# Fourier products as three rounded products, and latents' squares added up before their token sums

### Which function is being tuned?

```
u_f, q_lat, kv_lat, k_rope, gate_logits = split(h @ w_in)
f = real(fft2(u_f as (256 tokens, 4 groups, 128), over tokens and columns of a group))
q  = (q_lat  * rsqrt(mean(q_lat**2)  + eps) * q_norm)  @ w_q_up
kv = (kv_lat * rsqrt(mean(kv_lat**2) + eps) * kv_norm) @ w_kv_up
```

### What does the change do?

The Fourier operands become pairs of a rounded and a low part. `dft` is now the rounded part, made by ACT from `dft_raw` behind `mix_splits(14)`, and `dft_lo` the rest, made by DVE. `uf_hi` is made by ACT behind `mix_splits(15)`, `uf_lo` by DVE. `pf` is written rounded by ACT, and `pf_lo` by DVE from the bank, four tiles of 128 x 512, behind `mix_splits(20)` and `mix_splits(21)` and ahead of the rope turns. PE does three fp32r products where there was one fp32 product, and waits on `dft_split`, `u_split` and `pf_split`. The transfer of the matrices waits for the fourth unit of the mixing layer.

The squares of the latents are added by DVE: `lsq[:, 0]` takes up tiles 1 and 2, `lsq[:, 3]` takes up tile 4. These three additions stand in DVE's loop at u = 3, 4 and 6, each behind `mix_splits(u)` and ahead of the rope parts. PE then waits for `lat_summed` and does two products with the matrix of ones in place of five.

```
-            pool.wait_ge(tiles_read, SLOTS + PH["mix"].first)
-            pool.dma_start(dft[:], io["dft"]).then_inc(ld_dft, 16)
+            pool.wait_ge(unit_done, PH["mix"].first + SLOTS)
+            pool.dma_start(dft_raw[:], io["dft"]).then_inc(ld_dft, 16)
...
-            mix_splits(X_Q, 3)
+            mix_splits(X_Q)
+            act.wait_ge(ld_dft, 16)
+            nc.scalar.activation(dft[:], dft_raw[:], ACT.Copy).then_inc(dft_hi, 1)
+            mix_splits(X_Q + 1)
+            act.wait_ge(lat_ready, 5)
+            nc.scalar.activation(uf_hi[:], uf[:], ACT.Copy).then_inc(u_hi, 1)
+            mix_splits(X_Q + 2)
...
+            def sum_latents(u):
+
+                j = {3: 0, 4: 1, 6: 3}[u]
+                a = 3 * (j // 3)
+                dve.wait_ge(ls_sq, j + 2)
+                last = nc.vector.tensor_tensor(lsq[:, a, :], lsq[:, a, :], lsq[:, j + 1, :], ALU.add)
+                if u == 3:
+                    step(last)
+                else:
+                    last.then_inc(lat_summed, 1)
...
                 if u:
                     mix_splits(u)
+                if u in (3, 4, 6):
+                    sum_latents(u)
                 for part in ROPE_AT.get(u, ()):
                     rope_angles(part)
...
-            mix_splits(X_GA, X_K - X_GA)
+            mix_splits(X_GA, X_Q + 1 - X_GA)
+            dve.wait_ge(dft_hi, 1)
+            nc.vector.tensor_tensor(dft_lo[:], dft_raw[:], dft[:], ALU.subtract).then_inc(dft_split, 1)
+            mix_splits(X_Q + 1)
+            dve.wait_ge(u_hi, 1)
+            nc.vector.tensor_tensor(uf_lo[:], uf[:], uf_hi[:], ALU.subtract).then_inc(u_split, 1)
+            mix_splits(X_Q + 2)
...
             mix_splits(X_GB, 2)
+            for j in range(4):
+                dve.wait_ge(pf_ready, j + 1)
+                part = (slice(0, P), j // 2, slice(2 * (j % 2), 2 * (j % 2) + 2), slice(0, SEQ))
+                nc.vector.tensor_tensor(pf_lo[part], ps[4 + j][:, :].rearrange("p (g n) -> p g n", n=SEQ), pf[part], ALU.subtract).then_inc(pf_split, 1)
...
-                    for j in range(5):
-                        pe.wait_ge(ls_sq, j + 1)
-                        at_ = 0 if j < 3 else SEQ
-                        last = nc.tensor.matmul(ps[4][:, at_:at_ + SEQ], ones, lsq[:, j, :], start=j in (0, 3), stop=j in (2, 4))
+                    pe.wait_ge(lat_summed, 2)
+                    for j in range(2):
+                        last = nc.tensor.matmul(ps[4][:, j * SEQ:(j + 1) * SEQ], ones, lsq[:, 3 * j, :], start=True, stop=True)
...
-            pe.wait_ge(ld_dft, 16)
+            pe.wait_ge(dft_split, 1)
+            pe.wait_ge(u_split, 1)
...
-                    last = nc.tensor.matmul(ps[4 + j][:, (g % 2) * SEQ:(g % 2 + 1) * SEQ], uf[:, g, (j // 2) * P:(j // 2 + 1) * P], dft[:, 0, :], start=True, stop=True)
+                    out, tokens = ps[4 + j][:, (g % 2) * SEQ:(g % 2 + 1) * SEQ], slice((j // 2) * P, (j // 2 + 1) * P)
+                    nc.tensor.matmul(out, uf_hi[:, g, tokens], dft[:, 0, :], start=True, stop=False)
+                    nc.tensor.matmul(out, uf_hi[:, g, tokens], dft_lo[:, 0, :], start=False, stop=False)
+                    last = nc.tensor.matmul(out, uf_lo[:, g, tokens], dft[:, 0, :], start=False, stop=True)
...
-            pe.wait_ge(pf_ready, 4)
+            pe.wait_ge(pf_split, 4)
...
+                    nc.tensor.matmul(out, pf[:, c, g, part], dft[:, d_, :], start=c == 0 and f == 0, stop=False)
+                    nc.tensor.matmul(out, pf[:, c, g, part], dft_lo[:, d_, :], start=False, stop=False)
+                    last = nc.tensor.matmul(out, pf_lo[:, c, g, part], dft[:, d_, :], start=False, stop=c == 1 and f == 1)
```

More of the change, by code:

```diff
@@ L246, in build @@
         krot = new("krot", [P, SEQ])
+        uf_hi = at("uf_hi", [P, 4, SEQ], F32R, spot[0])
         lat = new("lat", [P, 5, SEQ])
+        uf_lo = at("uf_lo", [P, 4, SEQ], F32R, spot[0])
         uf = new("uf", [P, 4, SEQ])
-        dft = new("dft", [P, 5, SEQ])
+        dft = new("dft", [P, 5, SEQ], F32R)
         gates = new("gates", [P, 16, SEQ])
@@ L257, in build @@
         vt = new("vt", [P, 2, 512])
-        pf = new("pf", [P, 2, 4, SEQ])
+        dft_raw = at("dft_raw", [P, 5, SEQ], F32, spot[0])
+        pf = new("pf", [P, 2, 4, SEQ], F32R)
+        pf_lo = at("pf_lo", [P, 2, 4, SEQ], F32R, xb_at)
         rot = at("rot", [P, HEADS, SEQ], F32, ring_at)
@@ L261, in build @@
         fhi = new("fhi", [P, 4, SEQ], F32R)
+        dft_lo = at("dft_lo", [P, 5, SEQ], F32R, spot[0])
         flo = new("flo", [P, 4, SEQ], F32R)
@@ L318, in build @@
         own_hi, own_lo, scale_ready, mix_scaled, mix_shifted = (sem(n) for n in ("own_hi", "own_lo", "scale_ready", "mix_scaled", "mix_shifted"))
+        lat_summed = sem("lat_summed")
+        dft_hi, u_hi, dft_split, u_split, pf_split = (sem(n) for n in ("dft_hi", "u_hi", "dft_split", "u_split", "pf_split"))
         c_ready, b_tap, lo_added = sem("c_ready"), sem("b_tap"), sem("lo_added")
@@ L2529, in _ @@
                 mix_tile(u, None)
-            pe.wait_ge(pf_ready, 4)
+            pe.wait_ge(pf_split, 4)
             for g in range(4):
-                for c in range(2):
-                    nc.tensor.matmul(ps[4 + g][:, 0:SEQ], pf[:, c, g, 0:P], dft[:, 1 + c, :], start=c == 0, stop=False)
-                    last = nc.tensor.matmul(ps[4 + g][:, 0:SEQ], pf[:, c, g, P:2 * P], dft[:, 3 + c, :], start=False, stop=c == 1)
+                out = ps[4 + g][:, 0:SEQ]
+                for c, f in ((c, f) for c in range(2) for f in range(2)):
+                    part, d_ = slice(f * P, (f + 1) * P), 1 + 2 * f + c
+                    nc.tensor.matmul(out, pf[:, c, g, part], dft[:, d_, :], start=c == 0 and f == 0, stop=False)
+                    nc.tensor.matmul(out, pf[:, c, g, part], dft_lo[:, d_, :], start=False, stop=False)
+                    last = nc.tensor.matmul(out, pf_lo[:, c, g, part], dft[:, d_, :], start=False, stop=c == 1 and f == 1)
                 last.then_inc(four2, 1)
```

### What does the profiler show before the change?

One profiled execution on the slowest core, in us unless ns is written; L12 is line 12 of the kernel. 1 busy time (PEld: TensorE's weight loads), 2 busy tenths in 40 slices (PEclk: granted clock), 3 DMA queues, 4 the chain that ended last, 5 costly groups with the idle time before them and its releaser, 6 DMA issues.

```text
span 1266.5 us, 28548 instructions
## 1 busy us (share of the span) xinstructions
PE 1240.5 (98%) x10299; PEld 1199.0 (95%) x10299; DVE 993.2 (78%) x1822; ACT 696.8 (55%) x1144; POOL 53.8 (4%) x93
## 2 busy tenths in 40 slices
PE   8999999999999999999999999999999999999997
PEld 8998898999999999999998999998999999999986
DVE  6898569988978998998876887766787668877653
ACT  6876546655633544755554655554475566555542
POOL 0002000010011000000000000000000000000000
PEclk9999999999999999999999999999999999999999
DMA  7541225788878687588865366665455335666650
GB/s 274 154 130 35 85 68 167 261 272 274 299 273 275 214 303 236 171 299 271 291 220 169 96 210 184 183 218 177 138 179 188 117 118 183 197 184 182 217 183 34
DMA packets 64201, 244.71 MB, mean 193 GB/s; under 512 B 7136, under 2 KB 7424, under 8 KB 64128
## 3 DMA queue, kind: packets, MB, share of 16 engines
q1 hardware_dynamic: 53472, 204.77, 49.1%
q0 software_dynamic: 10656, 38.93, 10.1%
HBM read 242.63 MB, written 1.05 MB: 192 GB/s over the span
## 4 chain that ended last, share of the span: by engine, by line
PE 79%; DVE 3%; ACT 1%; issue 1%; ACTq 0%; DVEq 0%
PE ps L1902 19%; PE ps L1901 19%; PE ps L1903 19%; PE ps L2262 8%; PE ps L2263 4%; PE ps L1916 1%; PE ps L1922 1%; PE ps L1917 1%; PE ps L2462 1%; PE ps L2464 1%; PE ps L2463 1%; DVE wlo L421 1%; PE ps L2573 1%; PE ps L2319 1%; DVE xb L1504 0%
## 5 line engine op out<-in xcount | busy, mean ns | idle before, releaser
L414 ACT ACTIVATE whi<-raw 128x1024 fp32r<-128x1024 f32 (+1 forms) x360 | 400.2, 1113 | 293.2 <-PE ps L1903 171.8
L1901 PE MATMUL ps<-hhi,whi 128*128 128x258 f32 (+4 forms) x1944 | 554.7, 285 | 4.4 <-DVE hlo L1092 1.7
L1902 PE MATMUL ps<-hlo,whi 128*128 128x258 f32 (+4 forms) x1944 | 552.7, 284 | 0.0
L1903 PE MATMUL ps<-hhi,wlo 128*128 128x258 f32 (+4 forms) x1944 | 547.3, 282 | 0.0
L421 DVE TENSOR_TENSOR wlo<-raw,whi 128x1024 fp32r<-128x1024 f32 (+1 forms) x360 | 463.7, 1293 | 73.5 <-ACT whi L414 68.8
L1901 PEld LDWEIGHTS ps<-hhi,whi 128*128 128x128 f32 x1944 | 367.8, 189 | 7.1 <-DVE wlo L421 5.6
L1903 PEld LDWEIGHTS ps<-hhi,wlo 128*128 128x128 f32 x1944 | 369.2, 190 | 0.0
L1902 PEld LDWEIGHTS ps<-hlo,whi 128*128 128x128 f32 x1944 | 367.8, 189 | 0.3
L2262 PE MATMUL ps<-aboth,whi 128*128 128x512 f32 x462 | 161.8, 395 | 0.0
L2263 PE MATMUL ps<-aboth,wlo 128*128 128x256 f32 x462 | 129.4, 280 | 0.0
L2262 PEld LDWEIGHTS ps<-aboth,whi 128*128 128x128 f32 x462 | 86.7, 188 | 20.1
(11 more groups left out here) (442 smaller groups left out, 1545.6 us busy)
## 6 DMA issues: line engine op xcount, KB each, us to landing
raw<-in_w_up SPq DMA_DIRECT2D x176, 512.0 KB, 4.1
raw<-in_w_down SPq DMA_DIRECT2D x64, 704.0 KB, 4.2
ring<-in_ada_w POOLq DMA_DIRECT2D x72, 512.0 KB, 5.1
raw<-in_w_mix SPq DMA_DIRECT2D x48, 512.0 KB, 3.5
raw<-in_w_a_in SPq DMA_DIRECT2D x32, 512.0 KB, 3.7
raw<-in_w_b_cx SPq DMA_DIRECT2D x16, 512.0 KB, 4.8
raw<-in_w_a_out SPq DMA_DIRECT2D x8, 512.0 KB, 3.6
raw<-in_w_b_gate SPq DMA_DIRECT2D x8, 512.0 KB, 4.6
```

The lines of the kernel that those rows point to most:

```text
L414: nc.scalar.activation(whi[:, s, 0:blocks * P], raw[:, s, 0:blocks * P], ACT.Copy).then_inc(hi_split, 1)
L1901: nc.tensor.matmul(out, whi[:, s, w], rhi(k0 + k), start=first and k == 0, stop=False)
L1902: nc.tensor.matmul(out, whi[:, s, w], rlo(k0 + k), start=False, stop=False)
L1903: ins = nc.tensor.matmul(out, wlo[:, s, w], rhi(k0 + k), start=False, stop=last and k == blocks - 1)
```

### What were the times without the change?

| | |
|---|---|
| median of three runs | 1268.98 us (1268.36 to 1269.14) |
| the profiled execution's own time | 1268.2 us |
| its span, first to last instruction | 1266.5 us |
| PE busy | 1240.5 us, 98% |
| DVE busy | 993.2 us, 78% |
| ACT busy | 696.8 us, 55% |
| mean granted TensorE clock | 0.998 |

### What was predicted before the run?

The prediction took PE, busy 98% of the span, as the bound. It summed - 1.84 (Fourier products) + 3.7 (wait at the token sums) + 1.5 (lower clock) = + 3.36 onto 1268.98, giving 1272.3 us, range 1270.3 to 1274.4.

### Faster or slower?

Run time stayed within half a per cent, up by 0.33%.

The changed kernel takes 1273.24 us (median of 7 runs, 1272.58 to 1274.21), against 1268.98 for the kernel before on the same chip (7 runs, 1268.36 to 1269.62). The ratio is 1.0033, with a 95% interval of 1.0024 to 1.0042: slower by 4.3 us (3.0 to 5.3). The profiled execution takes 1273.14 us, 1271.4 of it span, and its mean granted clock is 0.993 (0.998 before).

What follows compares the result with a forecast made beforehand.

Steps and rivals of the forecast that it cites:

- The lateness of the sum: At the latents' token sums: PE waits 4.9 us for DVE's last addition, a loss of 3.7 us after saved products.
- The clock: Behind PE's wait at the token sums: products restart at the lower clock, costing 1.5 us (bounds 0 and 2.0).
- The clock holds: Rival, at the token sums: same wait but no cold restart, + 1.9 us, 1270.8 us; chance 0.22.
- The Fourier products: In Fourier stages one and two: three rounded products replace each plain one, gaining 0.62 and 1.22, together 1.84 us.
- The covers: Split operands' copies and subtractions on ACT and DVE fit idle gaps or finish before PE needs them: cost 0.
- stage two waits for `pf_lo`: Rival, at Fourier stage two: slower DVE subtractions from banks use up the cover; 1273.3 with one microsecond lost; chance 0.07.
- Sums ready in time: Rival, at the token sums: DVE's additions end before PE arrives, both halves gain, - 3.1 us, 1265.9 us; chance 0.05.

Runs made afterwards that it cites:

- busy_wait: The changed kernel with 17 idle products of 128 columns ahead of PE's wait on the additions: 1270.78 us, ratio 1.0013 to the kernel before.
- add_at_4: The changed kernel with DVE's second addition ahead of `mix_splits(4)` and the last right behind it: 1266.90 us, ratio 0.9987 to the kernel before.
- sums_behind_unit9: The changed kernel with PE's two token-sum products moved behind unit 9, DVE's order unchanged: 1267.29 us, ratio 0.9987 to the kernel before.
- fourier_only: The changed kernel's Fourier products, with the token sums as in the kernel before (five plain products): 1267.09 us, ratio 0.9983 to the kernel before.
- add_at_5: The changed kernel with the last addition behind `mix_splits(5)` instead of `mix_splits(6)`: 1269.32 us, ratio 1.0005 to the kernel before.

### Why was the prediction right, and where it was not?

**The lateness of the sum.** Right in place, cause and size. The prediction had the last addition behind the `wlo` of `mix_splits(6)` and PE waiting 4.9 us; the trace has this order and 4.9. With `busy_wait` to separate the terms, the wait less the saved products is 3.73 us, against the forecast's 3.7. `add_at_4` and `sums_behind_unit9`, which take away the lateness in two unlike ways, are both rid of the wait, so the cause is shown and not only read.

**The clock.** The mechanism was right, the term too small: 1.84 us where 1.5 stood. I had allowed that part of the low time falls into the wait. It does, some 2.8 us of it (from 929.8 to 932.66), but the clock comes back only four microseconds after the products have restarted, nearly as long as the 4.41 us that the prediction took from the kernel's start. The upper bound of 2.0 was closer. That the start runs at the lower level was read from its spacing alone, while the windows of the trace before put the clock at 1.00 there; `busy_wait` bears the reading out, with 34 half-products of 128 columns in 3.96 us at 1.00, 0.116 each against 0.22. That waits of up to 1.7 us leave the clock alone holds for the trace of before; behind the 1.96 us at the start of after it fell. *The clock holds* is refuted by the windows of after, and by `busy_wait`, which makes it hold and ends where that rival would put it: + 0.13%, 1.5 us, for its + 1.9.

**The Fourier products.** -1.84 forecast, -1.78 measured in the trace, -2.2 (-3.3 to -1.0) in `fourier_only`. A rounded product is spaced 0.12, a plain one 0.431, so three of the one take 0.83 of the other, as the working had it.

**The covers.** DVE's timeline of after has the new work in the gaps where the prediction put it:

```profile
960.68 1.22 DVE L1812 TENSOR_TENSOR uf_lo<-uf,uf_hi 128x1024 fp32r<-128x1024 f32 x1
...
977.83 2.48 DVE L1841 TENSOR_TENSOR pf_lo<-ps,pf 128x512 fp32r<-128x512 f32 x4
```

`dft_lo` comes ahead of `uf_lo`, and both are done more than twelve microseconds ahead of stage one (975.13). The four `pf_lo` take 2.48 for the estimated 2.7 and end at 980.31, 3.4 us ahead of stage two (983.68); the cover was put at 3.1. PE waits for none of them, so *stage two waits for `pf_lo`* did not happen.

**The total.** 1272.3 forecast, 1273.24 measured; by the trace + 3.79 for + 3.36, and most of the difference is the clock's term.

**What was wrong** stands in a rival. *Sums ready in time* was priced at -3.1 us, on the sentences that DVE's and ACT's further work on the latents hangs on unit 8 and moves along, and that no later wait of PE exists that does not itself follow PE. They hold while PE is late, as in the changed kernel, but not when PE gains: then the latents' scaling follows DVE's own full queue, which the additions make longer, and unit 14's split hangs behind it by ACT's rounding, two table loads, sines and a gate, with 0.75 us of slack. With the sums in time and nothing else, the gain measured is 1.6 us (0.5 to 2.8) in either version; at unit 14 a new wait took back 1.55 us where PE was 1.28 ahead, and 0.70 where it was 1.05 ahead. The price of -3.1 is reached only with ACT's order changed as well (0.9972 and 0.9977, - 3.05 and - 2.82 in the traces).

What stays open: why the clock falls within the wait in one kernel and behind it in another, and why it falls behind the wait at the kernel's start in some executions and not in others. One trace of each kernel doesn't say how often either happens.

### What carries over to other kernels?

When an engine is busy 98% of the time, look up what the operand of a moved or merged step stands behind on its own engine's queue: here an addition of 0.42 us, written two splits too late, cost 3.7 us of waiting, with the three saved products already taken off, and 1.8 us of slow clock. Price both signs: a wait on the bounding engine costs its length and, as here, perhaps a stretch at the lower clock, and a saving on it is worth only as much as the next chain on the other engines has slack, so read that slack (the row of the producer's end beside the row of the consumer's start) before counting a gain. When a gain comes out short, look for the new small wait downstream and reorder the engine that it names; the reordering may be worth nothing by itself and still release the gain.

### What did the runs show of the hardware?

In the trace of `add_at_5` a pause of 2.73 us with no product is followed by the lower clock, and not at once: the products run at the full clock for about 1.4 us after it and then at the lower one for 3.5, at a cost of 1.5 us, not much less than the 1.84 of the pause of 4.9 us. A shorter pause can be followed by it too: in the trace of after the 1.96 us at the kernel's start is followed by a granted clock of 0.50 and a loss of 1.53 us against the trace of before, where the same wait was 1.71 and the clock held. The wait of 1.53 us ahead of unit 5 leaves no such stretch in any of the traces.

At the lower level products of 256 columns are spaced 0.213 instead of 0.1185 us, and a stretch of 3.96 us filled with idle products of 128 columns kept the level at 1.00 over the same wait. In the first microseconds of a trace the spacing tells more than the clock's column: in `fourier_only` the products of 272 columns from 8 to 13 us are spaced 0.227, as those of after at 0.50 are, and the windows there show 1.00.
